# One block per layer for mixer, routing and experts, with the expert placement split in two

## The edit

Mixer, routing and experts of a layer become functions that are put into one block, each engine running its three parts in turn, with no barrier and no clearing of semaphores between them. (In layer 1 the front of the mixer keeps its own block.) The choice of experts goes over the first two tiles and then the other three, not four and one. Placement first lays only ranks 0 to 63 of every expert into the 32 first slots, straight from the expert's number and the rank, and issues the first gathers; blocks, bases and the overflow slots follow, with their matrix products behind the first pair's transposes and ahead of its up-products. The inverse root takes one step in place of two in each of its three rounds where it has one column. Clearing of the gather buffers and some copies are gone, and the scaling of the residual moves from the routing into the experts' first five pairs. The diff, without what only changes indentation or the place of buffers:

```diff
-        return self.S.bank[7 if i < NT - 1 else 6][0:n, i * 36:(i + 1) * 36]
+        return self.S.bank[7 if i < EARLY else 6][0:n, i * 36:(i + 1) * 36]
...
     for _ in range(3):
+        if y.shape[-1] == 1:
+            link(V.tensor_scalar(t, y, y, h, ALU.mult, ALU.mult))
+        else:
             link(V.tensor_tensor(t, y, y, ALU.mult))
             link(V.tensor_tensor(t, t, h, ALU.mult))
         link(V.scalar_tensor_tensor(y, t, 1.5, y, ALU.add, ALU.mult))
...
             for i in range(NT):
-                if i < NT - 1:
                     pe.wait_ge(ln.done, PLACE[R.order[i]] + 1)
                     R.turn(pe, i)
                 if i > 0:
                     R.product(pe, i - 1)
+        R.product(pe, NT - 1)
...
-            def _(pool):
-                pool.wait_ge(R.ready, NT)
-                nc.gpsimd.memset(xg[:], 0.0).then_inc(xg_zero, 1)
+            def gpsimd(pool):
                 pool.wait_ge(S.x_stored, 16 * NT * (layer + 1))
                 pool.wait_ge(d_gather, 1)
...
-                choose(0, FINAL)
-                choose(FINAL, NT)
+                choose(0, EARLY)
+                choose(EARLY, NT)
...
+                V.tensor_tensor(val, oh.rearrange("p t k e -> p (t k) e"), C(f"assignment{layer}").unsqueeze(2).to_broadcast([P, 2 * NT, NE]), ALU.mult)
+                dve.wait_ge(p_prefix, 1)
                 for k in range(2):
                     ins = V.tensor_tensor(prod[:, :, k, :], oh[:, :, k, :], bank[0][:, 0:NT * NE].rearrange("p (t e) -> p t e", e=NE), ALU.mult)
                 link(ins)
+                link(V.reduce_sum(rank.rearrange("p (t k) -> p t k", k=2), prod, AX.X))
                 for half in range(2):
                     s = slice(NT * half, NT * (half + 1))
+                    V.tensor_tensor(ohp[:, s, :], C("iota")[:, 0:SLOTS].unsqueeze(1).to_broadcast([P, NT, SLOTS]),
+                                    rank[:, s].unsqueeze(2).to_broadcast([P, NT, SLOTS]), ALU.is_equal).then_inc(d_place, 1)
...
                 dve.wait_ge(p_place, 1)
                 for c in range(2):
+                    ins = V.tensor_scalar(sidx[SLOTS * c:SLOTS * (c + 1), 0:PAIRS], bank[5][0:SLOTS, c:NE:2], ABSENT, None, ALU.add)
                 link(ins)
+                V.tensor_scalar(gidx[:, 0:PAIRS], sidx[:, 0:PAIRS], 1, None, ALU.arith_shift_right).then_inc(d_gather, 1)
...
+                V.tensor_scalar(cmpb, C("iota")[0:NE, 0:OVER], bend, None, ALU.is_ge).then_inc(d_more, 1)
...
                 dve.wait_ge(p_over, 1)
...
+                V.tensor_scalar(meta[:, NE:MAXB], row, float(NE - 1), None, ALU.min).then_inc(d_meta, 1)
...
                 keep_busy(T, bank[7], ident, 8)
                 pe.wait_ge(xg_in[0], 16)
                 x_transposes(0, range(KT))
+                pe.wait_ge(d_more, 1)
+                for i in range(2 * NT):
+                    mm = T.matmul(MORE_PS, ohp[:, i, :], val_more[:, i, :], start=(i == 0), stop=(i == 2 * NT - 1), skip_group_check=True)
+                T.matmul(OVER_PS, C("ones")[0:NE, 0:1], cmpb, start=True, stop=True, skip_group_check=True).then_inc(p_over, 1)
                 for b in range(PEELED):
...
+                    if b == 0:
+                        pe.wait_ge(d_meta, 1)
                     pe.wait_ge(W.in2[b % SLOT2], 32 * (b // SLOT2 + 1))
...
+def layer_block(nc, W, mixer, routing, experts):
+
+    with nc.Block(no_gpsimd_drain=True) as block:
...
+        @block.vector
+        def _(dve):
+            mixer.vector(dve)
+            routing.vector(dve)
+            experts.vector(dve)
...
         with Weights(nc, S, 0) as W:
-            even_mixer(nc, S, W)
-            moe(nc, S, W)
+            layer_block(nc, W, even_mixer(nc, S, W), *moe(nc, S, W))
```

More of the change, by code:

```diff
@@ L34 @@
 ORDERS = [[4, 0, 1, 2, 3], [0, 1, 2, 3, 4]]
+EARLY = 2
 HALF = DM // 2
@@ new lines, in even_mixer @@
+    sem, A = W.named("m0_"), MAP["first"]
+    sb = Span(nc, "m0_", A, A + 2 * W13)
+    w = [sb(f"w{c}", [P, KT, 512]) for c in range(4)]
+    wo = Span(nc, "m0_", MAP["second"], MAP["rest"])("wo", [P, KT, DM])
+    sb = rest(nc, "m0_", 6016)
+    wg = sb("wg", [P, KT, 32])
+    wgu = sb("wgu", [P, GH * GK])
+    place_one = sb("place_one", [1, 32])
+    one_row = sb("one_row", [1, TOK // 2])
+    sb = rest(nc, "m0_", 0)
+    xp = sb("xp", [P, 4, 512])
+    hist = xp[0:15, 3, :]
+    v = sb("v", [P, 3, VW])
@@ new lines, in even_mixer @@
+    mixT = sb("mixT", [P, 4, P])
+    sq = mixT
+    C = Constants(sb, S, "even", "const")
+    sb = Span(nc, "m0_", A + 2 * W13, A + 3 * W13)
+    qk = sb("qk", [P, 3, QK])
+    r = sb("r", [P, 3, VW])
+    la = sb("la", [P, NT, 256])
+    bT = sb("bT", [P, 2, P])
+    dm_ = sb("dmid", [P, 2, P])
+    de = sb("dend", [P, 2, P])
+    e1 = sb("e1", [P, 4, 2, P])
+    q1 = sb("q1", [P, 2, 2, P])
+    k1, k2 = e1[:, 1, :, :], e1[:, 2, :, :]
+    gT = e1[:].rearrange("p a m n -> p (a m n)")[:, 0:TOK]
@@ new lines, in even_mixer @@
+    q2 = sb("q2", [P, 2, P])
+    k2t = sb("k2t", [P, 256])
+    sT = sb("sT", [P, GH, P])
+    co = sb("co", [P, VW])
+    er = co
+    sb = Span(nc, "m0_", A + 3 * W13, A + 4 * W13)
+    xT = sb("xT", [P, KT, TOK])
+    ln = RowNorm(nc, sb, sem, "mix", 2)
+    W.mixed = ln.done
+    pw = sb("pw", [P, 4, P])
+    state = sb("state", [P, 2, 2, GV])
+    state_s = sb("state_s", [P, 2, 2, GV])
+    pscale = sb("pscale", [P, 4])
+    gn = sb("gn", [P, 1])
+    ssq = sb("ssq", [P, GH])
+    rs, rh, rq = sb("rs", [P, GH]), sb("rh", [P, GH]), sb("rq", [P, GH])
@@ new lines, in cat @@
+    def cat(j):
+        return xT[:, :, ORDER[j] * P:ORDER[j] * P + ROWS[ORDER[j]]]
+    x_in, c_in, g_in, up_in, small, ln_in = [sem(f"x_in{i}") for i in range(3)], sem("c_in"), sem("g_in"), sem("up_in"), sem("small"), sem("ln_in")
+    w_in = [sem(f"w_in{c}") for c in range(4)]
+    wo_in = sem("wo_in")
+    p_xT, a_xT, p_g, a_g = sem("p_xT"), sem("a_xT"), sem("p_g"), sem("a_g")
+    p_in, in_sb = sem("p_in"), sem("in_sb")
+    p_z, a_gate, d_la, p_b, d_d, a_exp, d_q, p_s, d_s = (sem(x) for x in ("p_z", "a_gate", "d_la", "p_b", "d_d", "a_exp", "d_q", "p_s", "d_s"))
@@ new lines, in gpsimd, with tensor, project, out_pool @@
+    def gpsimd(pool):
+        for j, dst in ((1, S.o["pool_state_sample"]), (4, S.o["pool_state_prompt"])):
+            n = ROWS[ORDER[j]]
+            pool.wait_ge(in_sb, 4 * j + 4)
+            pool.dma_start(dst[0, 0], xp[n - 15:n, j % 4, :]).then_inc(S.out_pool, 16)
+        pool.wait_ge(S.out_pool, 32)
+    def tensor(pe):
+        T = nc.tensor
+        pe.wait_ge(c_in, 16)
+        for t, n in enumerate(ROWS):
+            if t % 2 == 0:
+                pe.wait_ge(x_in[t // 2], 16)
+            for h in range(2):
+                i = 2 * t + h
+                if i >= 4:
+                    pe.wait_ge(a_xT, i - 3)
+                for q in range(4):
+                    k = 4 * h + q
+                    mm = T.transpose(bank[i % 4][:, q * P:q * P + n], x_tok[0:n, t, k * P:(k + 1) * P], ident[0:n, 0:n])
+                mm.then_inc(p_xT, 1)
+        pe.wait_ge(a_xT, 2 * NT)
+        pe.wait_ge(g_in, 16)
+        pe.wait_ge(d_one, 1)
+        for h in range(2):
+            for k in range(KT):
+                q = k % 4
+                mm = T.matmul(bank[4 + h][32 * q:32 * q + 32, 0:272], wg[:, k, :], xT[:, k, h * 272:(h + 1) * 272], start=(k < 4), stop=(k >= 4 and q > 0))
+            mm = T.matmul(bank[4 + h][0:32, 0:272], place_one[:], one_row[:], start=False, stop=True)
+        mm.then_inc(p_g, 1)
+        def project(j, c):
+            t = ORDER[j]
+            n = ROWS[t]
+            if j == 0:
+                pe.wait_ge(w_in[c], 16)
+                if c >= 2:
+                    pe.wait_ge(in_sb, c - 1)
+            if j == 1:
+                pe.wait_ge(in_sb, 3)
+                for k in range(KT):
+                    for g in range(4):
+                        mm = T.matmul(bank[0][DEC * g:DEC * (g + 1), :], xT[:, k, t * P:t * P + n], w[g][:, k, :], start=(k == 0), stop=(k == KT - 1))
+                mm.then_inc(p_in, 4)
+                return
+            if j >= 2:
+                pe.wait_ge(in_sb, max(8, 4 * j + c - 1))
+            for k in range(KT):
+                mm = T.matmul(bank[c % 2][0:n, :], xT[:, k, t * P:t * P + n], w[c][:, k, :], start=(k == 0), stop=(k == KT - 1))
+            mm.then_inc(p_in, 1)
+        def out_pool(j):
+            lower, upper = (bank[i] for i in OUT_BANKS[j])
+            pe.wait_ge(a_pool, j + 1)
+            pe.wait_ge(wo_in, 16)
+            if j == 1:
+                pe.wait_ge(in_sb, 4 * NT)
+            if j >= 2:
+                pe.wait_ge(d_y, j - 1)
+            out_half(T, lower, upper, ORDER[j], cat(j), wo, range(4, 8))
+        def out_heads(j):
+            lower, upper = (bank[i] for i in OUT_BANKS[j])
+            pe.wait_ge(a_c, j + 1)
+            out_half(T, lower, upper, ORDER[j], cat(j), wo, range(0, 4)).then_inc(p_y, 1)
+        def between(j, i):
+            if j + 2 < NT:
```

(237 more changed lines are left out.)

904 lines of the change are left out of this document (323 added, 581 removed).

## The program it belongs to

```python
def hier_moe(h, wg, bg, we, be, w1, w3, w2):
    g_logits = xf @ wg + bg
    g_sel = jnp.argmax(g_logits, axis=-1)
    g_prob = jax.nn.softmax(g_logits, axis=-1)[tok, g_sel]
    e_logits = (xf @ we + be).reshape(T, N_GROUPS, EXPERTS_PER_GROUP)[tok, g_sel]
    top_v, top_i = lax.top_k(e_logits, TOP_K)
    gate = jax.nn.softmax(top_v, axis=-1) * g_prob[:, None]
    eid = g_sel[:, None] * EXPERTS_PER_GROUP + top_i
    y = grouped_experts(x, eid, gate, w1, w3, w2)
    # per expert: (silu(x @ w1[e]) * (x @ w3[e])) @ w2[e], weighted by gate
...
for layer in range(2):
    h = layernorm(ALPHA * h + mixer(h), ln_mix)
    h = layernorm(ALPHA * h + hier_moe(h, ...), ln_ffn)
```

## Where the time went without the edit

| | |
|---|---|
| time, median of 3 (lowest, highest) | 1191.21 us (1186.81, 1195.45) |
| the profiled execution | 1195.44 us, span 1193.7 us |
| TensorE busy | 1032.5 us, 87% |
| VectorE busy | 393.6 us, 33% |
| ScalarE busy | 219.7 us, 18% |
| GpSimd busy | 124.5 us, 10% |
| mean granted TensorE clock | 0.925 |
| HBM read, written | 269.02 MB, 24.72 MB |
| layer 0: mixer, routing, experts | to 264 us, 264 to 297 us, 297 to 542 us |
| layer 1: mixer, routing, experts | to 852 us, 852 to 884 us, 884 to 1152 us |

### One profiled run, no edit

The page is one execution under the profiler, slowest core; times in us unless marked ns, Lnnn a source line. Parts: engine busy times, 40 slices in busy tenths (PEclk is TensorE's granted clock), DMA queues, the critical chain, the costliest instruction groups (busy, mean ns, idle before and its releaser), DMA issues. The chain is left out here.

```text
span 1193.7 us, 12071 instructions
## 1 busy us (share of the span) xinstructions
PE 1032.5 (87%) x4496; PEld 517.2 (43%) x4496; DVE 393.6 (33%) x1183; ACT 219.7 (18%) x523; POOL 124.5 (10%) x104
## 2 busy tenths in 40 slices
PE   6999999997998778896999779999779977888777
PEld 4445455456443223335454445554654322323322
DVE  0022236565111111124366364554821111111116
ACT  4121221023110011010333532221121111101100
POOL 0000000001111111113233310000011111111100
PEclk9999999997998889898999979998789989989877
DMA  9600006075899999758500038000939999997743
GB/s 325 261 1 1 1 19 275 1 297 236 319 421 420 419 420 421 311 213 295 185 3 3 4 122 344 18 18 19 396 118 418 418 420 421 421 406 307 294 157 124
DMA packets 66457, 276.71 MB, mean 232 GB/s; under 512 B 18930, under 2 KB 22995, under 8 KB 39968
## 3 DMA queue, kind: packets, MB, share of 16 engines
q1 hardware_dynamic: 50528, 252.99, 52.8%
q0 software_dynamic: 9856, 17.91, 4.1%
q10 hardware_dynamic: 6016, 5.06, 1.4%
HBM read 269.02 MB, written 24.72 MB: 246 GB/s over the span
## 5 line engine op out<-in xcount | busy, mean ns | idle before, releaser
L1902 PE MATMUL bank<-first,l_e_xT 128*64 128x512 f32 x1056 | 235.1, 597 | 9.3 <-DMA first<-in_expert_w 7.8
L1915 PE MATMUL bank<-second,l_e_hidT 128*64 128x512 f32 x528 | 149.2, 717 | 56.5 <-DMA second<-in_expert_w 53.0
L1902 PEld LDWEIGHTS bank<-first,l_e_xT 128*64 128x64 f32 x1056 | 82.3, 138 | 156.5 <-issue 156.5
L703 PE MATMUL bank<-m_w,m_xT 128*128 128x512 f32 x256 | 115.0, 605 | 1.5 <-ACT m_xp L510 1.5
L1990 DVE COPY l_e_y<-bank 128x512 f32<-128x512 f32 x66 | 45.6, 691 | 180.1 <-PE bank L1915 180.1
L1915 PEld LDWEIGHTS bank<-second,l_e_hidT 128*64 128x64 f32 x528 | 44.6, 161 | 137.5 <-issue 81.1
L1981 DVE TENSOR_TENSOR l_e_hid<-l_e_sil,bank 128x256 f32<-128x256 f32 x33 | 13.9, 421 | 250.0 <-ACT l_e_sil L1961 250.0
L1961 ACT ACTIVATE l_e_sil<-bank 128x256 f32<-128x256 f32 x33 | 12.7, 385 | 414.8 <-PE bank L1902 414.8
L1197 PE MATMUL bank<-m_w,m_xT 128*128 128x512 f32 (+1 forms) x192 | 81.1, 577 | 7.4 <-ACT m_xT L959 7.4
L703 PEld LDWEIGHTS bank<-m_w,m_xT 128*128 128x128 f32 x256 | 48.5, 194 | 59.4 <-issue 57.6
L1400 PE MATMUL bank<-m1a_wo,m1a_catP 128*128 128x512 f32 x128 | 60.2, 614 | 0.0
(11 more groups left out here) (340 smaller groups left out, 1102.4 us busy)
## 6 DMA issues: line engine op xcount, KB each, us to landing
first<-in_expert_w SPq DMA_DIRECT2D x132, 1024.0 KB, 19.7
second<-in_expert_w SPq DMA_DIRECT2D x66, 1024.0 KB, 21.7
m_w<-in_w_in_even SPq DMA_DIRECT2D x4, 2048.0 KB, 21.3
m_wo<-in_w_out_even SPq DMA_DIRECT2D x1, 4096.0 KB, 27.9
x_rows<-x_tok SPq DMA_DIRECT2D x8, 512.0 KB, 3.5
m_w<-in_w_in_odd SPq DMA_DIRECT2D x2, 2048.0 KB, 21.3
m1a_wo<-in_w_out_odd SPq DMA_DIRECT2D x1, 4096.0 KB, 13.5
c_y<-y_rows SPq DMA_DIRECT2D x4, 1024.0 KB, 10.0
```

Source lines behind the costliest of these rows:

```text
L703: mm = T.matmul(bank[c % 2][0:n, :], xT[:, k, t * P:t * P + n], w[c][:, k, :], start=(k == 0), stop=(k == KT - 1))
L1902: mm = T.matmul(UP_PS[SLOTS * c:SLOTS * (c + 1), :], xT[:, k, SLOTS * c:SLOTS * (c + 1)], W.w13(pair, c)[:, :, k, :], start=(k == 0), stop ...
L1915: mm = T.matmul(Y_PS[h][SLOTS * c:SLOTS * (c + 1), :], hidT[:, f, SLOTS * c:SLOTS * (c + 1)], W.w2(pair, c)[:, f, h * HALF:(h + 1) * HALF] ...
```

## Expected

Bound by small VectorE steps between mixer and experts, by the 420 GB/s weight stream inside the experts. Layer 0 9.5, layer 1 2.5, roots and barriers 3: 15 us, 1191 to 1176; predicted 1176.5 us, range 1169 to 1185.

## Timing with the edit

Change in run time: -0.7%.

| | before | after |
|---|---|---|
| median of 20 runs (lowest, highest), us | 1191.01 (1185.63, 1199.26) | 1184.86 (1175.67, 1190.97) |
| ratio after : before, 95% interval | | 0.993 [0.991, 0.995] |
| the profiled execution, us | 1195.44 | 1175.67 |
| its mean granted TensorE clock | 0.925 | 0.937 |

The change makes the kernel faster by 0.7% (0.5 to 0.9%), 6 to 11 us; the medians differ by 6.2 us. The two profiled executions lie 19.8 us apart, and that isn't the change's size: the one shown here is the fastest of its 20. Its mixer of layer 0 alone, which the change hardly touches, was 4.2 us shorter, and over the seven profiles of this study that stage took 259.6 to 265.8 us. So stages are compared here, each from the last store of `x_rows`, not sums.

A forecast was written before the change was run, and what follows sets the result against it.

The forecast's parts named there:

- That an earlier first product shifts the rest of its layer: Both layers: whatever brings the first pair's up-products forward shifts the rest of the layer by as much.
- The list in layer 0, 8.7 us earlier: Layer 0, list of gathers: ready at 278.3, 8.7 us earlier, with 10 us from last choice to list, before 13.1.
- From the list to the up-products, 9 us: Layer 0: 9 us from list to up-products in place of 10.1, without the second boundary but with the overflow's products ahead.
- The gain of layer 0: Layer 0, mixer to experts: a gain of about 9.5 us in all.
- Layer 1, 2.5 us: Layer 1, mixer to experts: earlier list, boundary and 3.77 us of keep-busy products gone, TensorE perhaps at low clock; 2.5 us gained.
- the 1 us that the forecast gave to the earlier list: Layer 1: the gather waits for the store of x_rows, which doesn't move, so the earlier list gains only 1 us.
- the low clock as the rival: First pair, both layers: half clock doubles its 7.09 us; with the overflow's steps 18 us lost against 15, giving 1194.
- Its other half: Both layers, ahead of the first pair's up-products: the overflow's steps hold these products 2 us more in each layer.
- Shorter inverse roots and barriers behind the layers, 3 us: Shorter inverse roots at the head of layer 1, semaphore barriers falling away after both layers: perhaps 3 us gained.
- The sum: Whole kernel: all gains together 15 us, from 1191 to 1176.
- within 1%: Whole kernel: the case that its time stays within 1% of the kernel before, chance 0.33.
- faster by over 1%: Whole kernel: the case that it gets faster by over 1%, chance 0.62.

## Review

### Why the forecast was right in direction and too large

**The main cause of the gain.** The kernel is 0.7% faster (ratio 0.993, interval 0.991 to 0.995) because in layer 0 the first up-products (the first pair's products with w1 and w3) free a weight buffer earlier, so that the 420 GB/s weight stream starts again 7.5 us sooner after the mixer's last store (32.3 in place of 39.8 us). Undone alone, the early list of gathers (formed ahead of the overflow arithmetic) is worth 4.7 us on this way and the joined block of mixer and routing 2.2 us; with both undone the up-products started 32.6 us after the store, as before the change (32.7), the load came at 42.3 us, and the 7.5 us were gone. Together the two weigh more than their sum: the gather's delays add (4.6 and 3.9 us alone, 8.8 together), while what it saves by flying after the weights and not among them (4.3 in place of 7.2 us) is saved only once. What stayed in with both undone, the choice over two and three tiles among it, put layer 0's gather no earlier by itself (23.9 us, before 23.7). In layer 1 the same change brought that load only 1.9 us forward.

**That an earlier first product shifts the rest of its layer: right.** From the first freed load to the next stage layer 1 took 259.5 to 261.0 us in seven kernels (before, after and five variants) whose loads came 34.7 to 39.5 us after the mixer. In layer 0, where the loads came 32.1 to 42.3 us after it, the rest took 235.2 to 238.8 us; kernels with the same layer 0 differ by as much.

**The list in layer 0, 8.7 us earlier: right.** The forecast put 14.2 us from the last store to the list, and 14.4 were measured, against 22.9 before: 8.5 us. The last choice began 5.1 us earlier and took 9.7 in place of 13.1 us to the list.

**From the list to the up-products, 9 us: mis-sized, 11.2 us.** It had taken 10.1 before, with a block boundary in it. The gather now leaves while the last weights are still coming in, and its transfers are in flight for 7.2 us (median) in place of 4.3; with the list formed 4.6 us later, into an empty queue, they flew 4.3 us again. The Trainium skill, "DMA: Bandwidth & Descriptors", section "Queues, rings and completion order", says that each of the 16 engines takes turns between the queues that have work for it, a packet at a time. The longer flight, 7.2 us with the DMA share at 1.01 from 275 to 280 us, agrees. The keep-busy products (dummy products that fill TensorE's wait for the gather), 7.18 us of them with 0.50 of the clock granted from 275 to 280 us and 0.80 in the 5 us after, end at 283.07 us as well, so that two things end together there and a shorter flight alone would have given nothing back. With the mixer back in its own block the gather flew 4.3 us and landed near 287 us, and the transposes still began only with the end of the keep-busy products, at 288.72. The gain of layer 0 was 7.5 us, not 9.5.

**Layer 1, 2.5 us: right in kind, 1.9 measured.** The first gather waits for the mixer's store and leaves 20.4 us after its issue, before as after, though its list is now ready 7.1 us ahead of it: the 1 us that the forecast gave to the earlier list came to nothing. The store sits behind 12 MB of weights on SyncE's queue; with the store put in front, the gather left after 14.5 us. The same section of the Trainium skill says that on each engine the descriptors of a queue are consumed in ring order. The trace agrees: the 128 KB store landed 20.5 us after its issue with the weights in front of it. The up-products did start 4.2 us earlier, since the second block boundary is gone. But TensorE then had nothing to do for 3.5 us, was granted 0.59 of the full clock from 865 to 870 us (a mix of the levels of 1.2 and 2.4 GHz), and its first up-products took 9.37 in place of 7.09 us. With 22 in place of 8 keep-busy products the clock granted there was 1.00, they took 7.09, and the next load came 2.8 us earlier. I had named the low clock as the rival by which all would be lost, in both layers; it struck in one, by 2.3 us on these products and not by twice their length. Its other half, 2 us more in each layer for the overflow's products ahead of them, was smaller too: they lasted 1.3 us in layer 0 and 2.3 in layer 1, where 0.8 us had lain between transposes and up-products before.

**Shorter inverse roots and barriers behind the layers, 3 us: the step that failed.** One round of the root goes from 0.58 to 0.51 us from start to start, 0.2 us for three rounds; the first row block at the head of layer 1 is normed 11.2 in place of 11.5 us after the layer's start. From the last scatter to the next stage it takes 4.7 us after and 4.3 before in layer 0, 3.9 and 3.7 in layer 1: nothing fell away there, and I had put in a gain for barriers without a row that showed one on the path.

**The sum.** The ways that the trace shows give 9.4 us (7.5 and 1.9) where 12 were forecast for them, and little of the other 3 came: 15 us forecast, 6 to 11 measured, which is only just inside the range (1184.9 us, its upper end 1185) and in "within 1%", not in "faster by over 1%". That the joined block helps was half of the story: it gave 2.2 us in layer 0 and took 1.8 in layer 1, where it moved the keep-busy products away from the wait that they had covered. With the mixer back in its own block the kernel took 1181.0 us, ratio 0.9897 (0.986 to 0.9934), no slower than the changed one.

**What stays open.** With both parts undone the kernel still measured 0.9957 (0.9924 to 0.9989) of the one before, though the loads came 2.5 us later in layer 0 and 1.3 earlier in layer 1. Some microseconds may lie in what was kept, or in chance: which, was not settled.

### What to carry to other kernels

Before shortening a chain, look at what else its last instruction waits for: here the list came 8.5 us earlier in layer 0 and 5.5 in layer 1, and in layer 1 a store queued behind prefetched weights took all of it. When work moves ahead of a wait, see what TensorE does in the wait that is left: here 2.7 to 3.8 us of idling were followed by first products of 8.3 to 9.7 us in place of 7.09, and dummy products whose number stayed as it was ended 3.5 us too early in one layer and just as the data landed in the other. Where a transfer gets an earlier start, ask which transfers it will then meet.

### What the runs showed of the hardware that I had not expected

A barrier of all engines made layer 1 faster: with one put back between mixer and routing the next weights were asked for 35.8 us after the last store, without it 37.5. With it TensorE's dummy products came later and no idle time was left ahead of the real ones, which took 7.09 us; without it 3.53 us were idle and they took 9.37.

The load of ScalarE's function table moved. Before, its 1.28 us ran at 297.00 us, while the first up-products were at work; after, with two more waits in the program ahead of the first use, it ran at 292.71, behind the products (that the waits moved it was not tested):

```profile
292.71 1.28 ACT L1957 ACT_TABLE_LOAD   x1 [7.79 <-PE bank L1894]
294.00 0.38 ACT L1957 ACTIVATE l_e_sil<-bank 128x256 f32<-128x256 f32 x1
```

The first pair's second half is that much later (its turn of the hidden rows begins 2.3 us after the end of the up-products in place of 0.9), but the loads it releases, at 299.69 us, still come before the queue runs empty (DMA share 1.02 from 295 to 305 us).
